# SSD carries the first token tile into the second by scaled inputs and one product per group; mLSTM maxima blocks are built 384 columns at a time

**Trace summary.** One profiled execution on the slowest core, in us unless ns is written; L12 is line 12 of the kernel. 1 busy time (PEld: TensorE's weight loads), 2 busy tenths in 40 slices (PEclk: granted clock), 3 DMA queues, 4 the chain that ended last, 5 costly groups with the idle time before them and its releaser, 6 DMA issues.

```text
span 1224.1 us, 15816 instructions
## 1 busy us (share of the span) xinstructions
PE 1173.5 (96%) x6591; PEld 631.8 (52%) x6591; DVE 336.1 (27%) x599; ACT 264.9 (22%) x428; POOL 36.5 (3%) x64
## 2 busy tenths in 40 slices
PE   7999999999999999999999999999999999999996
PEld 6999999874444444444444444443444444434442
DVE  5885444753211111111111121112111111111112
ACT  6564455721111111111111111111111111111112
POOL 2230001000000000000000000000000000000000
PEclk9999999999999999999999999999999999999999
DMA  7743332569789999999999999999999999999995
GB/s 243 279 145 138 138 138 95 206 240 397 298 368 426 429 428 428 428 428 429 428 429 428 428 428 428 429 429 428 429 428 428 428 428 429 428 428 428 428 429 207
DMA packets 50232, 442.50 MB, mean 361 GB/s; under 512 B 7694, under 2 KB 9818, under 8 KB 25755
## 3 DMA queue, kind: packets, MB, share of 16 engines
q1 hardware_dynamic: 49738, 440.78, 86.6%
q0 software_dynamic: 464, 1.31, 0.3%
HBM read 441.02 MB, written 1.05 MB: 361 GB/s over the span
## 4 chain that ended last, share of the span: by engine, by line
PE 43%; DMA 33%; ACT 1%; DVE 1%; issue 1%; SPq 0%; DVEq 0%; ACTq 0%
DMA ring<-in_w_gate_up_dram 33%; PE bank L1435 32%; PE bank L1429 5%; PE bank L1516 2%; PE bank L1440 1%; ACT conv L708 1%; PE bank L1490 1%; PE bank L1484 0%; PE bank L1154 0%; PE bank L1156 0%; PE bank L1155 0%; PE bank L1364 0%; DVE ringr L918 0%; DVE xy L1123 0%; PE bank L1143 0%
## 5 line engine op out<-in xcount | busy, mean ns | idle before, releaser
L1435 PE MATMUL bank<-ring,conv 128*64 128x512 f32 x3024 | 667.2, 595 | 24.6 <-ACT conv L708 14.5
L1435 PEld LDWEIGHTS bank<-ring,conv 128*64 128x64 f32 x3024 | 210.0, 137 | 444.7 <-issue 391.5
L1066 DVE TENSOR_SCALAR conv<-bank 128x512 f32<-128x512 f32 x32 | 22.1, 691 | 664.9 <-PE bank L1435 664.9
L1154 PE MATMUL bank<-ringr 128*128 128x256 f32 x416 | 120.5, 290 | 3.3 <-DVE ringr L761 1.8
L1429 PE MATMUL bank<-dec,xp 128*128 128x64 f32 x1024 | 117.9, 273 | 0.0
L704 ACT ACTIVATE conv<-conv 128x512 f32<-128x512 f32 x32 | 20.2, 630 | 448.8 <-DVE conv L1066 448.8
L1429 PEld LDWEIGHTS bank<-dec,xp 128*128 128x128 f32 x1024 | 116.9, 192 | 0.8 <-DVE dec L1049 0.8
L1154 PEld LDWEIGHTS bank<-ringr 128*128 128x128 f32 x416 | 80.8, 194 | 4.2 <-DVE ringr L761 2.4
L710 ACT ACTIVATE conv<-bank 128x512 f32<-128x512 f32 x32 | 19.1, 597 | 230.0 <-PE bank L1435 230.0
L1155 PE MATMUL bank<-xl,ringr 128*128 128x256 f32 x224 | 64.3, 287 | 0.0
L1516 PE MATMUL bank<-conv,dec 64*128 64x512 f32 x256 | 63.6, 615 | 0.7 <-ACT conv L710 0.7
(11 more groups left out here) (287 smaller groups left out, 916.2 us busy)
## 6 DMA issues: line engine op xcount, KB each, us to landing
ring<-in_w_gate_up_dram SPq DMA_DIRECT2D x125, 2048.0 KB, 22.7
ring<-in_w_down_dram SPq DMA_DIRECT2D x63, 2048.0 KB, 19.8
ring<-in_w_in_dram SPq DMA_DIRECT2D x12, 2048.0 KB, 8.0
ring<-in_w_out_dram SPq DMA_DIRECT2D x4, 2048.0 KB, 8.1
ring<-in_w_in_dram SPq DMA_DIRECT2D x2, 1024.0 KB, 8.8
vz<-in_w_gate_up_dram SPq DMA_DIRECT2D x1, 2048.0 KB, 11.1
xy<-in_w_gate_up_dram SPq DMA_DIRECT2D x1, 2048.0 KB, 9.2
qk<-in_w_gate_up_dram SPq DMA_DIRECT2D x1, 2048.0 KB, 18.4
```

The source lines that it names most:

```text
L1066: V.tensor_scalar(gmin, hg[:, :], LIMIT, None, ALU.min).then_inc(s_g, 1)
L1154: mm(out, lhs_hi, rhs_hi, start=start, stop=False)
L1435: ins = mm(bank[hf * SL:(hf + 1) * SL, :], lhsT[hf], rhs[hf], start=start, stop=stop)
```

**Old kernel.**

| what | value |
|---|---|
| median of three runs | 1225.62 us |
| time of the profiled execution | 1225.84 us |
| its span | 1224.1 us |
| mean granted TensorE clock | 0.999 of full |
| PE busy | 1173.5 us (96%) |
| DVE, ACT, POOL busy | 336.1, 264.9, 36.5 us |
| HBM read | 441.02 MB, 361 GB/s over the span |
| chain that ended last | PE 43%, DMA 33% |

**Computes.**

```python
# SSD: y_t = sum over s <= t of (C_t . B_s) * exp(a_(s+1) + ... + a_t) * xd_s, per head
xd = xs * dt[..., None];  a = dt * a_neg
decay_in = jnp.exp(_segsum(a))
cb = jnp.einsum('bclgn,bcsgn->bgcls', cc, bc)          # 2 groups of 8 heads share B and C
y_diag = jnp.einsum('bgecls,bcsgep->bclgep', cb[:, :, None] * decay_in, xd)
decay_to_end = jnp.exp(a_cs[..., -1:] - a_cs)
states = jnp.einsum('bcsgn,bgecs,bcsgep->bcgepn', bc, decay_to_end, xd)
y_off = jnp.einsum('bclgn,bcgepn,bgecl->bclgep', cc, states, jnp.exp(a_cs))
# mLSTM: the weights of a row are exp(log_d - m_row), m_row a running maximum
m_row = jnp.maximum(log_inter, jnp.max(log_d, axis=-1))
sc = jnp.einsum('bclhk,bcjhk->bhclj', q, k) * jnp.exp(log_d - m_row[..., None])
# experts
hh = xb @ w_gu[e] + b_gu[e];  out = act @ w_dn[e] + b_dn[e]
```

**Change tried.** In SSD the block from tile 0 into tile 1 is no longer made for each head. The inputs of tile 0 are scaled once by the decay to the end of the tile (`xe`, all 16 heads in one operation), one product per group of 8 heads multiplies them by the group's unmasked C and B products, and the result is scaled by each head's decay into tile 1 and added to `yssm` (`carried_in`). Both decays stand in `ends`. In mLSTM the negated maxima are stored as 384 columns (tile 0, tile 1, tile 1 again), the mask has three blocks, and each of its three terms is added to the bank by one matmul. `dsp` now lies in `dec`.

```diff
-        negG = sb("negG", [H_LSTM, T])
+        negG = sb("negG", [H_LSTM, 3 * P])
...
+        xe = convf[:, 2 * D:3 * D]
+        carried = convf[:, 0:512]
...
-            diagonal(negm[:, :], ALU.is_ge, -BIG, -1, [[1, P]])
+            for b in (0, 2):
+                diagonal(negm[:, b * P:(b + 1) * P], ALU.is_ge, -BIG, -1, [[1, P]])
...
             ac.wait_ge(s_gte, 1)
+            S.activation(ends[:, :, :], ends[:, :, :], ACT.Exp).then_inc(s_ends, 1)
...
-                S.activation(dec[:, h % 3, 0:2 * P], B[h % 2][:, 0:2 * P], ACT.Exp)
-                S.activation(dec[:, h % 3, 2 * P:3 * P], B[h % 2][:, 2 * P:3 * P], ACT.Exp,
-                             bias=r0[:, h:h + 1]).then_inc(s_dec, 1)
+                S.activation(dec[:, h % 3, 0:2 * P], B[h % 2][:, 0:2 * P], ACT.Exp).then_inc(s_dec, 1)
...
-                V.tensor_scalar(negG[:, :], gates[:, 3, :], -1.0, None, ALU.mult)
+                V.tensor_scalar(negG[:, 0:T], gates[:, 3, :], -1.0, None, ALU.mult)
+                V.tensor_scalar(negG[:, T:], gates[:, 3, P:], -1.0, None, ALU.mult)
...
-                V.tensor_copy(r0[:, :], B[5][:, 64:80]).then_inc(s_gte, 1)
+                V.tensor_copy(ends[:, 0, :], B[5][:, 64:80])
+                V.tensor_copy(ends[:, 1, :], B[5][:, 112:128]).then_inc(s_gte, 1)
...
+            def carried_in(g):
+
+                ve.wait_ge(s_yo, g + 1)
+                V.tensor_tensor(carried.rearrange("p (h d) -> p h d", h=8), B[4 + g][:, :].rearrange("p (h d) -> p h d", h=8),
+                                ends[:, 1, 8 * g:8 * g + 8].unsqueeze(2).broadcast_to([P, 8, HD_SSM]),
+                                ALU.mult).then_inc(s_yoe, 1)
+                ve.wait_ge(s_yoe, 2 * g + 1)
+                part = yssm[:, 1, g * 512:(g + 1) * 512]
+                V.tensor_tensor(part, part, carried, ALU.add).then_inc(s_yoe, 1)
...
-                V.tensor_tensor(dec[:, h % 3, :], dec[:, h % 3, :], cbm[:, h // 8, :], ALU.mult).then_inc(s_m, 1)
+                V.tensor_tensor(dec[:, h % 3, 0:2 * P], dec[:, h % 3, 0:2 * P], cbm[:, h // 8, 0:2 * P],
+                                ALU.mult).then_inc(s_m, 1)
+                if h == 1:
+                    ve.wait_ge(s_ends, 1)
+                    V.tensor_tensor(xe.rearrange("p (h d) -> p h d", h=H_SSM),
+                                    xd[:, 0, :].rearrange("p (h d) -> p h d", h=H_SSM),
+                                    ends[:, 0, :].unsqueeze(2).broadcast_to([P, H_SSM, HD_SSM]), ALU.mult).then_inc(s_xe, 1)
+                if h == 4 or h == 12:
+                    carried_in(h // 8)
...
                 mm(B[5][:, 64:80], tri_gt[:, :], at[:, 0, :], start=True, stop=True)
+                mm(B[5][:, 112:128], tri_le[:, :], at[:, 1, :], start=True, stop=True)
...
-                mm(bank[:, P:2 * P], a[:, 1, :], tri_le[:, :], start=True, stop=True)
-                mm(bank[:, 2 * P:3 * P], at[:, 1, h:h + 1].broadcast_to([P, P]), tri_le[:, :],
-                   start=True, stop=True).then_inc(s_seg, 1)
+                mm(bank[:, P:2 * P], a[:, 1, :], tri_le[:, :], start=True, stop=True).then_inc(s_seg, 1)
...
-                mm(B[3][:, c:c + HD_SSM], w[:, 2 * P:3 * P], xd0, start=True, stop=False)
-                mm(B[3][:, c:c + HD_SSM], w[:, P:2 * P], xd1, start=False, stop=True).then_inc(s_y, 1)
+                mm(B[3][:, c:c + HD_SSM], w[:, P:2 * P], xd1, start=True, stop=True).then_inc(s_y, 1)
+
+            def carry(g):
+
+                mm(B[4 + g][:, :], cbm[:, g, 2 * P:3 * P], xe[:, g * 512:(g + 1) * 512], start=True,
+                   stop=True).then_inc(s_yo, 1)
...
                 ssd_product(2 * n + 1)
+                if n == 1:
+                    pe.wait_ge(s_xe, 1)
+                    carry(0)
+                    carry(1)
...
-                mm(gb[:, 0:T], selh, negG_hi[:, :], start=True, stop=False)
-                mm(gb[:, 0:T], selh, negG_lo[:, :], start=False, stop=False)
-                mm(gb[:, 0:P], identb[:, :], negm[:, :], start=False, stop=True)
-                mm(gb[:, T:T + P], selh, negG_hi[:, P:T], start=True, stop=False)
-                mm(gb[:, T:T + P], selh, negG_lo[:, P:T], start=False, stop=False)
-                mm(gb[:, T:T + P], identb[:, :], negm[:, :], start=False, stop=True).then_inc(s_gb, 1)
+                mm(gb[:, 0:3 * P], identb[:, :], negm[:, :], start=True, stop=False)
+                mm(gb[:, 0:3 * P], selh, negG_hi[:, :], start=False, stop=False)
+                mm(gb[:, 0:3 * P], selh, negG_lo[:, :], start=False, stop=True).then_inc(s_gb, 1)
```

More of the change, by code:

```diff
@@ L112, in hybrid_block @@
               nc.sbuf_tensor("xl", [P, KT, T], f32r) as xl,
-              nc.sbuf_tensor("negG_lo", [H_LSTM, T], f32r) as negG_lo,
+              nc.sbuf_tensor("negG_lo", [H_LSTM, 3 * P], f32r) as negG_lo,
               nc.sbuf_tensor("mix_hi", [P, KT, T], f32r) as mix_hi,
@@ L127, in hybrid_block @@
         small_hi = sb("small_hi", [P, KT, 32], f32r)
-        negG_hi = sb("negG_hi", [H_LSTM, T], f32r)
+        negG_hi = sb("negG_hi", [H_LSTM, 3 * P], f32r)
         identr = sb("identr", [H_LSTM, H_LSTM], f32r)
@@ L171, in hybrid_block @@
         identb = sb("identb", [P, P], bf16)
-        negm = sb("negm", [P, P], bf16)
+        negm = sb("negm", [P, 3 * P], bf16)
         tri_le = sb("tri_le", [P, P])
@@ L192, in hybrid_block @@
         ls = sb("ls", [P, 6, TT, H_LSTM])
-        dsp = sb("dsp", [P, 7, TT * NS])
+        dsp = dec[:, :, :].rearrange("p a b -> p (a b)")[:, 0:7 * TT * NS].rearrange("p (a b) -> p a b", a=7)
         dtt = sb("dtt", [P, TT, H_SSM])
         at = sb("at", [P, TT, H_SSM])
-        r0 = sb("r0", [P, H_SSM])
+        ends = sb("ends", [P, 2, H_SSM])
         smT = xy[0:NS, 7 * T:8 * T]
@@ L259, in hybrid_block @@
             "conv_done"))
-        s_xsp, s_xse, s_cbp, s_cbe, s_seg, s_dec, s_m, s_y, s_yev = (sem(n) for n in (
+        s_xsp, s_xse, s_cbp, s_cbe, s_seg, s_dec, s_m, s_y, s_yev, s_ends, s_xe, s_yo, s_yoe = (sem(n) for n in (
             "xs_psum", "xs_evicted", "cb_psum", "cb_evicted", "seg_psum", "ssd_decay", "ssd_weights",
-            "ssd_y_psum", "ssd_y_evicted"))
+            "ssd_y_psum", "ssd_y_evicted", "end_decays", "xs_to_end", "carried_psum", "carried_added"))
         s_sp, s_gb, s_ld, s_sc, s_num, s_hl = (sem(n) for n in (
@@ L894, in _ @@
                     ve.wait_ge(s_y, h + 1)
+                    ve.wait_ge(s_yoe, 2 * half + 2)
                     for t in range(TT):
@@ L1344, in lstm_product @@
                     pe.wait_ge(s_pa, 4)
+                    pe.wait_ge(s_yoe, 4)
                 else:
```

**Estimate beforehand.** TensorE was taken to bound the kernel where the change acts, and the expert weights to bound its end. 1225.6 - 5.1 (SSD stage, net) - 2.4 (maxima blocks) = 1218.1 us, range 1216.0 to 1220.3 us.

**After the run.** Change in run time: -0.53%.

The changed kernel takes 1219.57 us (median of nine executions, 1217.85 to 1227.27). The kernel before, now with nine executions, takes 1227.19 us (1225.35 to 1235.68). The ratio is 0.9947 with a 95% interval of 0.9924 to 0.9970: faster by about 0.5%. The execution that was profiled is one of the slower ones, at 1223.96 us. It has a span of 1222.2 us and a mean granted clock of 0.993, where the profiled execution of before had 0.999. The first three of the nine, which answer to the median of three of the kernel before (1225.62 us), took 1223.96, 1223.96 and 1218.68 us, so their median is 1223.96 us.

What follows compares the result with a forecast made beforehand.

Steps and rivals of the forecast that it cites:

- TensorE's clock, taken as full everywhere: Whole kernel: the prediction names no clock and has no term for it; matmuls are priced at traced times, such as 0.22 us.
- The base of the sum: Whole kernel before the change: its time, 1225.6 us, from which the forecast savings were subtracted.
- Two matmuls less per SSD head, 7.2 us: SSD stage: two float32 matmuls removed from each of 16 heads, 16 x 0.447 = 7.2 us saved on TensorE.
- Two carry products added, 1.9 us estimated: SSD stage: two added products of 512 columns, 0.93 us each, cost 1.9 us of TensorE's time.
- The maxima blocks, 2.4 us estimated: mLSTM heads: three matmuls of 384 columns replace six, 1.00 us becomes 0.7 us, saving 8 x 0.3 = 2.4 us.
- The stream of expert weights moves with the mixers: Expert stage: TensorE frees ring slots 7.5 us sooner, so the whole stream, of unchanged length, moves 7.5 us sooner.
- The rival in which the stream keeps its place and the time stays at 1225.5 us: Expert stage: the stream's start does not move with TensorE, time stays at 1225.5 us; a result within 0.2% had 0.05.

**Why the prediction sized the saving rightly and missed on the clock.**

**The main cause.** The kernel is faster because TensorE, which works without a gap through the SSD heads and nearly so through the mLSTM heads, has 7.5 us less to do there, and the stream of expert weights that ends the kernel moves forward with it. The SSD stage went from 67.36 to 61.93 us (5.43 less) and the mLSTM stage from 36.57 to 34.47 us (2.10 less). A run shows that it is TensorE's work: with 32 throwaway float32 matmuls put back into the SSD heads, and everything else left as changed, the stage grew by 7.15 us and the kernel took 1227.4 us, level with the 1227.2 us before. With the SSD part alone it took 1222.7 us, and with both parts 1219.7 us on the same chip.

**The step that failed: TensorE's clock, taken as full everywhere.** The sum has no term for it. The one profiled execution of before had 0.999 of the full clock, and that was taken to hold for the changed kernel too. The first three executions of the changed kernel took 1223.96, 1223.96 and 1218.68 us. Their median of 1223.96 us lies 5.9 us above the 1218.1 us forecast and outside the range of 1216.0 to 1220.3 us. In the profiled one, also at 1223.96 us, the clock was at the lower of its two levels, 1.2 instead of 2.4 GHz, from 276 to 289 us. There the gather of the first expert's tokens took 6.92 us instead of 3.68, and the first eight expert products 5.28 instead of 3.65. Of the 7.5 us that the mixers saved, 5.9 were lost again. The range was too narrow for this: of ten more executions of the unaltered changed kernel, six took 1218.0 to 1220.0 us and four 1224.0 to 1224.6. The median of the first nine, 1219.6 us, lies within the range, 1.5 us above the forecast.

**The base of the sum was low as well.** The 1225.6 us came from three executions. Nine gave 1227.2, and 31 on the chip of the experiments again 1227.2. So the median of nine moved by 7.6 us, about the 7.5 us forecast, and the 1.5 us by which it lies above the forecast stand for the base and not for the saving. What sets the 2 us between three and nine executions wasn't traced.

**Two matmuls less per SSD head, 7.2 us: right.** A float32 matmul costs 0.22 us from start to start, for 64 columns as for 128, before and after. The 32 put back took 7.15 us. The Trainium skill, TensorE: Matmul & The Clock Gate, section Back-to-back issue gap, says that the spacing of matmuls in a stream is set by the weight load and the matmul together; that a product half as wide costs the same here agrees with it, as both load 128 columns of weights in each pass.

**Two carry products added, 1.9 us estimated: right.** The two products of 512 columns, one for each group of eight heads, took 1.78 us together. TensorE didn't wait for anything in the whole SSD stage, so VectorE's new work stayed off its path, as forecast: the scaling of the inputs (1.22 us), and for each group the scaling of the product and the addition (0.68 and 0.69 us).

**The maxima blocks, 2.4 us estimated: nearly right.** The block of three matmuls was put at 0.7 us and took 0.80, as each costs about 0.27 us. Ahead of it the step from the scores got 0.09 us shorter (0.31 to 0.22), which the estimate didn't have, so between the heads of a pair 0.31 us was gained, as 0.3 was forecast. From one pair to the next it was only 0.23 us, with the projection unit in between, and the first block came after a wait for VectorE. The stage gave 2.10 us in all. In a run with this part alone the median did not move (1227.9 against 1227.2 us, ratio 1.0, 0.998 to 1.0019), and four of its ten executions took 1230.1 to 1232.2 us. Its gain is shown in the stage, and by the 3.0 us between the SSD part alone and both parts together, and not by a time of its own.

**The stream of expert weights moves with the mixers: right.** The chain that ended last waits for DMA from 730 us or so, 25.4 us in each item, and one might think that nothing earlier counts. But the transfers wait for ring slots that TensorE frees: while TensorE was late at the first expert's products, from 286 to 291 us, the DMA moved 16 GB/s or less. From the second block of expert products to the end it took 930.2 us before and 929.9 us after. The rival in which the stream keeps its place and the time stays at 1225.5 us fell.

**What stays open: whether the change brings the fall of the clock.** Four profiled executions have it, near the positions product that counts each expert's tokens: two of the changed kernel, one with the maxima part alone, and one with the SSD matmuls put back. Each lost 5.9 us. All of these hold the maxima part. The profiled executions of the kernel before and of the SSD part alone don't have it. The times point the same way. In each of those three kernels four executions of ten lie in a group some 5 to 6 us above the rest. Of 44 executions of the kernel before, beside the experiments, one lies at 1232.0 us, as such a fall would put it, and five at 1234.6 to 1235.8, with mean clocks of 0.987 to 0.990; none of these was profiled. So the maxima part may make this fall more frequent, and then it gives back in some executions more than the 2.1 us that it saves. Why it should isn't known, as the instructions and the waits just ahead of the fall are the same with and without it. Filling two of TensorE's last three waits ahead of the first expert's gather with throwaway matmuls left none of ten executions near 1224 us, against four of ten, and the gather took 3.68 us. That speaks for these waits as a condition of the fall, and ten executions don't prove it.

**What to carry to other kernels.**

Where one engine works without a gap, price a change by its start-to-start times in that stage, multiply, and ask only whether the saving survives the stages behind it. A DMA-bound tail does not swallow a saving made ahead of it if its transfers wait for slots that are freed only behind the faster stage; compare the length from the first use of the stream to the end. A rank-one factor of a decay, applied to the inputs and to the result, turns one small product per head into one wide product per group. And before a forecast is given a narrow range, look at the spread of the times, and add the price of a halved clock in stretches where the matmul engine has short waits: here it was 5.9 us of a gain of 7.5. When some executions lie apart from the rest, count them for each variant, and ask of each part of the change whether it alone brings them.

**What the runs showed of the hardware that was not expected.**

TensorE's granted clock fell at one place of the instruction sequence, within 1 us of the start of the positions product, in four of seven profiled executions of six kernels, with schedules up to 8 us apart: at about 275.7 us in both executions of the changed kernel, at 283.3 us with the maxima part alone and at 283.8 us with the SSD matmuls put back. It stayed full there in the kernel before and with the SSD part alone, behind the same instructions and waits as long (0.95, 0.24 and 0.72 us), and in the run with two of these waits filled. What TensorE had done before the fall was short work with short waits: in the changed kernel 0.95, 0.24 and 0.71 us from 268 to 275.4 us, and 0.61, 1.09 and 1.30 us from 241 to 250.5 us. No single idle gap of it was longer than 1.3 us in the 35 us ahead. While the clock was low TensorE was busy but for a wait of 0.90 us ahead of the first expert product, and the clock rose again in the middle of these products, about 13.6 us after its fall in all four traces. Each such fall cost 5.9 us (16.9 us from the positions product to the second block of expert products, against 11.0). A shorter one in the first mLSTM heads cost 1.5 us in two traces, with the SSD part alone and with the maxima part alone. It came behind a wait of 0.7 us for VectorE that all seven traces have.

The Trainium skill, TensorE: Matmul & The Clock Gate, Part 1, says that the clock has two levels, that activity decides between them, and that the activity is watched in windows that run free of the kernel, so that the number of matmuls at the lower level changes from run to run of one kernel. The traces agree on the two levels (0.50 and 1.00 in the stretches shown, and values between only in a stretch that holds a change). Six shorter and four longer executions of one unaltered kernel would fit windows that run free, but no run here shows that they are the reason, and the place of the fall did not move.
